# Retention output by token, two gating products on GpSimd, and three reorderings in a two-block layer kernel

**Trace summary.** One profiled execution on the slowest core, in us unless ns is written; L12 is line 12 of the kernel. 1 busy time (PEld: TensorE's weight loads), 2 busy tenths in 40 slices (PEclk: granted clock), 3 DMA queues, 4 the chain that ended last, 5 costly groups with the idle time before them and its releaser, 6 DMA issues.

```text
span 876.1 us, 12096 instructions
## 1 busy us (share of the span) xinstructions
PE 830.9 (95%) x4970; PEld 543.0 (62%) x4970; DVE 401.2 (46%) x827; ACT 304.1 (35%) x567; POOL 10.0 (1%) x12
## 2 busy tenths in 40 slices
PE   4999999999999899989898989999999999999997
PEld 2688874444444244424442443369999999898995
DVE  4499953111211111102111110058897787899675
ACT  5673133111111011101110111046736665756563
POOL 0000000000000000000000000000010000020000
PEclk9999999999999999999999999999999999999999
DMA  9999999999999999999999999974534444663542
GB/s 382 422 426 428 423 429 422 416 428 429 426 426 428 429 427 427 426 429 428 428 426 429 428 423 423 421 302 181 183 107 159 161 150 159 199 181 110 184 146 72
DMA packets 35144, 291.83 MB, mean 333 GB/s; under 512 B 11408, under 2 KB 11920, under 8 KB 13200
## 3 DMA queue, kind: packets, MB, share of 16 engines
q1 hardware_dynamic: 35088, 291.05, 81.3%
HBM read 288.94 MB, written 1.05 MB: 331 GB/s over the span
## 4 chain that ended last, share of the span: by engine, by line
PE 70%; DMA 24%; DVE 4%; SPq 1%; issue 1%; ACT 0%; ACTq 0%
PE bank L1585 18%; PE bank L1083 17%; DMA more<-in_expert_w 14%; PE bank L1122 8%; DMA ring<-in_expert_w 7%; PE bank L1629 5%; PE bank L446 4%; DMA ring<-in_ada_w 3%; PE bank L1648 3%; PE bank L1013 2%; DVE X L404 2%; PE bank L1054 2%; PE bank L1607 1%; PE bank L485 1%; PE bank L463 1%; PE bank L363 1%
## 5 line engine op out<-in xcount | busy, mean ns | idle before, releaser
L1083 PE MATMUL bank<-ring,xg 128*64 128x512 f32 x760 | 230.7, 603 | 14.8 <-DMA ring<-in_expert_w 14.8
L1083 PEld LDWEIGHTS bank<-ring,xg 128*64 128x64 f32 x760 | 71.4, 139 | 131.5 <-issue 106.3
L1585 PE MATMUL bank<-HH,halves 128*128 128x256 f32 x752 | 142.6, 286 | 0.0
L1083 PE MATMUL bank<-more,xg 128*64 128x512 f32 x256 | 117.0, 608 | 6.6 <-DMA more<-in_expert_w 6.6
L1585 PEld LDWEIGHTS bank<-HH,halves 128*128 128x128 f32 x752 | 119.1, 191 | 2.0 <-issue 1.0
L1122 PE MATMUL bank<-ring,X 128*64 128x512 f32 x384 | 114.3, 596 | 0.7 <-ACT X L1160 0.7
L1219 DVE TENSOR_TENSOR X<-X,bank 128x512 f32<-128x512 f32 x16 | 11.0, 687 | 217.0 <-PE bank L1083 217.0
L1585 PE MATMUL bank<-HL,halves 128*128 128x256 f32 x376 | 106.3, 283 | 0.0
L1475 DVE TENSOR_TENSOR halves<-raw,halves 128x1024 fp32r<-128x1024 f32 (+1 forms) x78 | 85.7, 1134 | 5.5 <-ACT halves L1467 5.5
L1232 DVE SCALAR_TENSOR_TENSOR ygL<-bank,small,ygH 128x512 fp32r<-128x512 f32 x32 | 24.0, 751 | 134.4 <-ACT ygH L1177 134.4
L1467 ACT ACTIVATE halves<-raw 128x1024 fp32r<-128x1024 f32 (+1 forms) x78 | 72.2, 973 | 7.8 <-DMA raw<-in_units 7.8
(11 more groups left out here) (385 smaller groups left out, 1240.5 us busy)
## 6 DMA issues: line engine op xcount, KB each, us to landing
ring<-in_expert_w SPq DMA_DIRECT2D x61, 2048.0 KB, 26.5
more<-in_expert_w SPq DMA_DIRECT2D x22, 2048.0 KB, 26.6
raw<-in_units SPq DMA_DIRECT2D x36, 1024.0 KB, 5.1
ring<-in_expert_w SPq DMA_DIRECT2D x21, 1024.0 KB, 27.3
ring<-in_ada_w SPq DMA_DIRECT2D x10, 2048.0 KB, 22.6
ring<-in_w_in SPq DMA_DIRECT2D x3, 2048.0 KB, 35.2
more<-in_ada_w SPq DMA_DIRECT2D x2, 2048.0 KB, 27.3
ring<-in_w_out SPq DMA_DIRECT2D x2, 2048.0 KB, 25.0
```

Source lines behind the costliest of these rows:

```text
L1083: t = pe.matmul(bank[3 + i][64 * x:64 * x + 64, :], xg[q % 2][:, k, o + 64 * x:o + 64 * x + 64], w[:, k, :], start=k == 0, stop=k == 7)
L1585: t = pe.matmul(ps[:, T * j:T * j + T], part(x[:, k, 128 * j:128 * j + 128]), part(y[:, k, :]), start=first and a == 0, stop=last and a == ...
```

**Old kernel.**

| what | value |
|---|---|
| median of three runs | 877.36 us |
| the profiled execution: its own time, its span | 877.36 us, 876.1 us |
| TensorE busy, share of the span | 830.9 us, 95% |
| VectorE, ScalarE, GpSimd busy | 401.2, 304.1, 10.0 us |
| the chain that ended last: TensorE, DMA, VectorE | 70%, 24%, 4% |
| HBM in slices 3 to 26 of 40 (44 to 570 us) | 416 to 429 GB/s |
| TensorE's waits, 585 us to the end | 0.2 us in all, one wait |
| the last operation on the gating norm of the mixer (L811, it signals `s_ln` 14) | starts at 67.52 us, 0.69 us |
| TensorE turning the first two attention heads (L1801), layer 0 | starts at 666.05 us; VectorE's scaling of them (L2280) starts at 664.10 us, 0.35 us |

**Computes.**

```python
def rg_lru(x, ...):                      # first block, mixer
    r = sigmoid(...); i = sigmoid(...)
    log_a = -LRU_C * r * softplus(-lam)
    a = exp(log_a)
    u = sqrt(-expm1(2.0 * log_a)) * (i * xf)
    h = scan(a, u)                       # h[t] = a[t] * h[t-1] + u[t]

def hybrid_layer(x, ...):                # second block, two layers
    h = rmsnorm_2(x, norm_w)             # its scale is 1 / rms per token
    proj = matmul(h, w_in)
    ya = moba_attention(aq, ak, av) * silu(ag)
    yb = retention(rotate(bq), rotate(bk), bv)    # (scores * decay) @ values
    yb = head_norm(yb, ret_norm_w) * silu(bg)
    yc = mlstm(...)
    yc = head_norm(yc * sigmoid(co), mlstm_norm_w) * silu(cg)
    return x + matmul(concatenate([ya, yb, yc]), w_out)
```

**Modification.** The square of `la` leaves ScalarE and the product of `lg` and `xc` leaves VectorE; both go to GpSimd. The retention output is computed by token at once: 12 matmuls of 64 columns in place of 8 by channel, and the copy and the four transposes behind them go. In layer 0 the matmul that spreads the scale over the partitions is issued ahead of the gate products, not between them. On VectorE two groups of operations move: the low halves of units 4 to 6, and the sums and scale of the second head norm. The rest renumbers semaphores.

```diff
@@ mixer_act, mixer_dve, and a new mixer_pool
-            act.wait_ge(s_a, 4)
-            act.activation(flat(lu), flat(la), ACT.Square).then_inc(s_aa, 1)
...
-            dve.wait_ge(s_sig, 8)
-            dve.tensor_tensor(flat(lg), flat(lg), flat(xc), ALU.mult).then_inc(s_aa, 1)
...
+        def mixer_pool():
+            pool.wait_ge(s_a, 4)
+            pool.wait_ge(s_ln, 14)
+            pool.tensor_tensor(flat(lu), flat(la), flat(la), ALU.mult).then_inc(s_aa, 1)
+            pool.wait_ge(s_sig, 8)
+            pool.wait_ge(s_conv, 12)
+            pool.tensor_tensor(flat(lg), flat(lg), flat(xc), ALU.mult).then_inc(s_aa, 1)
@@ r_out, r_turn, r_copy
-                    for j in range(2):
-                        for c, a in ((0, 0), (1, 128)):
-                            for x in range(2):
-                                h, o = 2 * j + x, 64 * x
-                                t = pe.matmul(bank[7][o:o + 64, T * j + a:T * j + T], bcv[:, c, h, 0:64],
-                                              r_decayed(h)[:, T * c:T * c + T - a], start=c == 0, stop=c == 1)
-                    t.then_inc(s_rO, 1)
-
-                def r_turn(l):
-                    pe.wait_ge(s_nE, 3 * l + 2)
-                    for i in range(2):
-                        for j in range(2):
-                            t = pe.transpose(bank[7][:, T * i + 128 * j:T * i + 128 * j + 128], yrT[:, j, 128 * i:128 * i + 128], ident)
+                    for h in range(4):
+                        for i, c, a in ((0, 0, 0), (1, 0, 128), (1, 1, 256)):
+                            t = pe.matmul(bank[7][:, T * i + 64 * h:T * i + 64 * h + 64], r_decayed(h)[:, a:a + 128], bcv[:, c, h, 0:64],
+                                          start=c == 0, stop=c == i)
                     t.then_inc(s_rO, 1)
...
-                def r_copy(l):
-                    act.wait_ge(s_rO, 2 * l + 1)
-                    act.activation(flat(yrT), bank[7][:, :], ACT.Copy).then_inc(s_nE, 1)
@@ TensorE's order
-                    if l:
-                        spread_pe(11, 0)
+                    spread_pe(11 if l else 6, 0)
                     pe.wait_ge(s_hl, MIXER_HALVES + 8 * l + 8)
                     gated_by_token(l, 0)
-                    if l == 0:
-                        spread_pe(6, 0)
                     gated_by_token(l, 1)
...
-                    r_turn(l)
@@ VectorE's order
-                        take(one, 2)
-                        low(l, 5, 0)
-                        take(one, 1)
+                        take(one, 3)
...
+                    low(l, 6, 0)
                     take(chain, 3)
                     low(l, 6)
...
+                    norm_sums(l, 1)
+                    norm_scale(l, 1)
                     a_max(l, 0)
-                    norm_sums(l, 1)
                     a_max(l, 1)
-                    norm_scale(l, 1)
```

More of the change, by code:

```diff
@@ L1786, in a_scores @@
                     elif j == 1:
-                        pe.wait_ge(s_nE, 3 * l + 1)
+                        pe.wait_ge(s_nE, 2 * l + 1)
                     else:
@@ L1807, in a_out @@
                     if j == 0:
-                        pe.wait_ge(s_nE, 3 * l + 3)
+                        pe.wait_ge(s_nE, 2 * l + 2)
                         pe.wait_ge(s_av, 2 * l + 2)
@@ L1970, in m_den @@
                     t.then_inc(s_den, 1)
-                def r_copy(l):
-                    act.wait_ge(s_rO, 2 * l + 1)
-                    act.activation(flat(yrT), bank[7][:, :], ACT.Copy).then_inc(s_nE, 1)
                 def norm_square(l, r):
                     if r:
-                        act.wait_ge(s_rO, 2 * l + 2)
+                        act.wait_ge(s_rO, l + 1)
                     else:
@@ L2078, in second_act @@
                     norm_weights(l, 0)
-                    r_copy(l)
                     norm_square(l, 1)
@@ L2303, in norm_gate @@
                 def norm_gate(l, r):
-                    dve.wait_ge(s_nE, 3 * l + 1 + 2 * r)
+                    dve.wait_ge(s_nE, 2 * l + r + 1)
                     if r:
@@ L2586, in build @@
         mixer_dve()
+        mixer_pool()
         first_gather()
```

**Predicted.** The prediction took the weight stream to set the pace from the mixer to 570 us and TensorE in the second block. Its terms, -1.5 + 0.6 + 0 = -0.9 us, gave 876.5 us, range 875.5 to 878.3.

**After the run.** The kernel now needs 0.57% more time.

The changed kernel is slower. Over seven runs it took 883.87 us (882.85 to 885.96); the kernel before, run seven times in all, took 878.41 us (877.28 to 881.53). The ratio is 1.0057, 95% interval 1.0044 to 1.007, so 0.57% or 5.0 us; the two medians lie 5.5 us apart. The forecast was 876.5 us, with a range to 878.3 us.

The account below looks back on a forecast made before the run.

Parts of the forecast that it names:

- The matmul count: Second block, retention output: 12 new matmuls take 1.29 us, so each layer loses 0.74 us, two layers 1.5 us.
- the mixer 0 us: Mixer: L823 slips some 0.7 us, VectorE's 1.00 us idle before L833 absorbs it; VectorE's saved 1.2 us is lost there.
- this rival: Mixer: GpSimd's products run longer or slow VectorE's row sums, chain 3 us later, 879.5 us; slower by over 0.2%: 0.11.
- 5.3 us: Mixer: possible time of one 1024-element GpSimd multiply, from 1.31 us for 256 elements; two from 68.2 end near 78.8 us.
- a late mixer: To 570 us the weight stream sets the pace; only a chain about 3 us later makes it lose time for good.
- The spread of the scale: Second block, layer 0: TensorE idles 0.6 us for VectorE's L2337, and nothing behind hands that back.
- VectorE's orders: VectorE's new orders leave halves and heads in time; the head scaling had 1.6 us to spare.

**Why the prediction was wrong.**

The forecast was 876.5 us, 0.9 us less than before. The measured outcome is 883.87 us against 878.41 us, 5.0 us more by the ratio of 1.0057 and 5.5 us by the medians. It has two causes. Edits of the second block make TensorE, which has no slack there, 3.05 us longer: this is the growth of the second block in a profile with the GpSimd products taken back. And the two GpSimd products hold VectorE in the mixer, which costs 2.1 us of the whole: measured over 12 runs with these products as the only change (ratio 1.0024, interval 1.0009 to 1.004). 3.05 + 2.1 = 5.15 us. So close an agreement is partly luck, as the second term alone has an interval of 0.8 to 3.5 us. Over 12 runs the kernel without the GpSimd products took 2.1 us more than before by the ratio (interval 1.0006 to 1.0041) and 3.1 us by the medians.

**The matmul count, the step that failed most.** The prediction took the 12 new matmuls of the retention output for 1.29 us, since a row of the mLSTM output had "x12" and 1.29 us, and so forecast that each layer loses 0.74 us. The row counts pieces, that is instructions in the trace, and each of these matmuls is two pieces. Its 12 were six matmuls, for two heads. The new output is 24 pieces and took 2.63 us. With this edit alone the second block grew from 288.73 to 290.25 us, so each layer became 0.76 us longer. That one term was off by 3.0 us, and it turned the sum from faster to slower. (Of the 7.4 us between 876.5 and 883.87 us, 1.05 us are no error of a term: the prediction started from 877.36 us, the median of three runs, and the kernel before has 878.41 us over seven.) The clue was on the page: the retention output before has 8 matmuls in its code and "x16" in its row.

The pieces show also why fewer columns did not help. 24 pieces in 2.63 us are 110 ns each though they stream only 64 columns; before, the 16 pieces with 64-column weights and 256 or 128 streamed columns were 91 ns each. The change made the 128-column side the weights. Rows of the kernel before bear this out. With weights of 128 columns and 128 streamed columns (L384 of the mixer) four pieces took 0.44 us, again 110 ns each; with weights of 64 columns and the same 128 streamed columns (L524) 16 pieces took 1.09 us, 68 ns each (from its chain of waits: start us, us, what):

```profile
83.15 0.44 PE bank L384 x4
83.58 1.09 PE bank L524 x16
```

The Trainium skill, in "TensorE: Matmul & The Clock Gate", section "LDWEIGHTS (loading the stationary operand)", puts a weight load at its column count over 1.2, in ns, so 107 ns for 128 columns; the 110 ns between pieces agree. No run here changed the weight width alone.

**GpSimd beside VectorE, a mechanism that was named but held unlikely.** The prediction gave the mixer 0 us: it reckoned when the two products would end, and took VectorE to be untouched. It also named this rival, at 879.5 us. Each product took less than reckoned (2.00 and 2.79 us, not 5.3 us), and both ended 6 us before use. But VectorE's row sums (each multiplies 512 elements by a scalar and adds them to a row) were running there, and the two that met the products took 2.27 and 2.73 us in place of 0.76 us. Each ended 0.55 us after the GpSimd instruction beside it had ended (71.03 and 73.78 us, against 71.58 and 74.34 us), as if most of it could run only then. When GpSimd computed the square twice more beside an unmoved ScalarE and VectorE, the row sums lost 3.0 us in the same way, so it is not a late result. The Trainium skill, in "SBUF — State Buffer", section "Who interferes with whom", says that a VectorE instruction with two SBUF inputs contends with a GpSimd instruction that reads SBUF, and calls the port pair that they share an exclusive lock. The row sums have two such inputs, and the 2.27 and 2.73 us agree.

The trace of the kernel before held the sign. The row of GpSimd's 256-element multiply, four of them at a mean of 1.31 us, is two at 0.91 us and two at 1.72 us, and beside the two long ones a pair of VectorE's subtractions of the second block (L1475) took 2.90 us in place of 2.35 us (from its timeline: start us, us, engine, line, operation):

```profile
626.56 0.91 POOL L2148 TENSOR_TENSOR scr<-scr,late 128x256 f32<-128x256 f32 x1
630.44 2.35 DVE L1475 TENSOR_TENSOR halves<-raw,halves 128x1024 fp32r<-128x1024 f32 x2
635.19 2.90 DVE L1475 TENSOR_TENSOR halves<-raw,halves 128x1024 fp32r<-128x1024 f32 x2
636.96 1.72 POOL L2148 TENSOR_TENSOR scr<-scr,late 128x256 f32<-128x256 f32 x1
```

Little absorbed the 3.5 us. The product of 1.2 us taken off VectorE gave 0.2 us, since VectorE now stood 1.12 us for ScalarE's square root at that place. The 1.00 us of idling ahead of the later additions took up another part: with the products as the only change, these additions began at 87.16 in place of 84.70 us. TensorE, which VectorE had awaited there, was itself 0.3 us late in that run, so some 2.1 us are GpSimd's (an estimate from these rows, 2.46 - 0.32 us); with the two added squares it is 2.0 us (2.07 - 0.06). That is the size of the 2.1 us in the repeated runs.

**From a late mixer to a late end.** The prediction held the DMA stream to set the pace to 570 us and a late mixer to be harmless unless it starved the stream; it does starve it. The first expert's matmuls free the slots for the next loads: the load behind them was issued at 138.39 us before and at 142.78 us in the changed kernel, each 3.6 us after these matmuls began. The lateness comes out whole to within about 1 us:

| profiled kernel | first expert starts, us | HBM GB/s, 135 to 155 and 155 to 175 us | first block ends, us (against before) |
|---|---|---|---|
| before | 134.77 | 419, 419 | 581.52 |
| retention output alone | 134.85 | 419, 422 | 581.57 (+0.05) |
| half in the gate chain alone | 136.36 | 405, 403 | 583.82 (+2.3) |
| all but GpSimd products | 136.71 | 404, 403 | 582.84 (+1.3) |
| spread first alone | 136.88 | 396, 403 | 583.10 (+1.6) |
| GpSimd beside, nothing moved | 138.53 | 369, 399 | 584.67 (+3.2) |
| changed kernel | 139.15 | 362, 391 | 586.91 (+5.4) |
| GpSimd products alone | 140.34 | 328, 401 | 586.53 (+5.0) |

("First block ends" is where VectorE's last addition of that block starts.) Lost bytes tell nearly the same: with GpSimd's products alone (91 + 18) GB/s over 20 us, at 427 GB/s, are 5.1 us, and for the changed kernel (57 + 28) GB/s are 4.0 us.

Not all the lateness is GpSimd's. Of the four kernels of the table that differ from before only in the second block, three still started the first expert 1.6 to 2.1 us late. Their granted clock shows where. The kernel with all but the GpSimd products had 0.86 from 5 to 30 us, where before had 1.00, and its 1.94 us were complete by 36 us. The other two had 0.77 from 120 to 135 us, where before had 0.89. The kernel with the GpSimd products alone lost 2.3 us up to TensorE's last step of the mixer's row chain (112.15 against 109.86 us) and the other 3.3 us behind it, at 0.80 from 110 to 135 us against 0.93. That is why single profiles show up to 5 us here, and repeated runs 2.1 us. Whether GpSimd's delay makes the low clock more likely stays open.

**The spread of the scale** (the matmul that copies each token's scale to all partitions, now issued ahead of the gate products). The prediction had 0.6 us for its wait, and with it alone the wait was 0.60 us. It cost 0.86 us, since the two pieces behind the idle stretch took 0.27 us longer. Right in mechanism, a third too small. In the changed kernel's profile this wait does not show: TensorE came there later, at a granted clock of 0.88 and then 0.78, and was 1.81 us behind past it.

**VectorE's orders.** The prediction said that they leave everything in time, and had looked only at the attention heads, which were in time. The low half of the next weights, put into the chain of small gate steps, was overlooked: 0.7 us in the changed kernel, at the turn of the gates, where TensorE then waits 0.5 us; with that half alone moved TensorE waited 0.8 us, and with all but the GpSimd products it lost 0.3 us in each layer.

So the sum should have read +1.5 (matmuls), +0.9 (spread), +0.7 (half in the gate chain), +2.1 (mixer) = +5.2 us in place of -1.5, +0.6, 0, 0.

**What to carry to other kernels.**

- Before a row prices a new operation, count the operations of the row's own code: here "x12" stood for six matmuls, and one wrong factor of two turned the sign. Fewer streamed columns gained nothing here once the weights were the wider side: 110 ns per piece with 64 as with 128 streamed columns.
- Before work goes to GpSimd in order to relieve VectorE, look at what VectorE does in those microseconds, not only at when the result is wanted. Beside VectorE instructions that read two SBUF tensors, two products of 4.8 us in all took 3.5 us from VectorE, more than the 1.2 us that they relieved it of.
- A mean over several instructions can hide two kinds: look at each of them before pricing from it.
- Where TensorE has no wait left, an early slot for a matmul whose input isn't there yet, or one 1.2 us operation inside a chain of 0.2 us steps, can cost its time in nearly full: here 0.86 us for a wait of 0.60 us, and 0.6 to 0.9 us for the operation.

**What the runs showed that I had not expected.**

- GpSimd's multiply of 1024 elements per partition took 2.00 us (one tensor with itself; 2.22 us the second time when it ran twice) and 2.79 us (two tensors), all beside VectorE. Its multiplies of 256 elements in the second block took 0.73 to 1.72 us. The prediction's 5.3 us came from their mean.
- A mixer late by some 4 us passed nearly undiminished through 430 us of a stream that had looked saturated. Most of it was lost in one place: the load behind the first expert was issued 4.4 us later, and from the ninth slice to the 26th the rate of HBM was 421 GB/s or more again.
- The granted clock moves a single run by about as much as this change did. The 29 runs of the kernel before on one chip took 876.86 to 884.07 us: the four with a mean clock of 0.983 took 880.97 us or more, the 14 with 0.988 or more 879.5 us or less.
